# Summed products and their norms by block of tokens, and gathering ahead of the down product, in a two-part transformer kernel

### What does this kernel compute?

```python
# first network, per layer
x = layer_norm(alpha * x + gate * mixer(modulate(x)), ln_g[layer, 0], ln_b[layer, 0])
# experts: the top 2 of 16 for each token, in one group of 4
ys = (silu(xb @ w_gate[e]) * (xb @ w_up[e])) @ w_down[e]
x = layer_norm(alpha * x + gate * scatter(ys * weight), ln_g[layer, 1], ln_b[layer, 1])

# second network, per layer (mixers: pool, stick breaking, s5, pool)
def rms_norm(x, g):
    return x * lax.rsqrt(jnp.mean(x * x, axis=-1, keepdims=True) + EPS) * g
h = h + mixer(rms_norm(h, mix_norm_g[i]))
h = h + memory_cross_attention(rms_norm(h, xa_norm_g[i]), mem_n, xa_wq[i], xa_wkv[i], xa_wo[i])
u = causal_conv(rms_norm(h, ffn_norm_g[i]) @ w_up)
val, gate = jnp.split(u, 2, axis=-1)
h = h + (silu(gate) * val) @ w_down
# at the end
return rms_norm(h, final_norm_g)
```

### What does the change do?

The last two units of a summed product go block by block: both units over the two banks of block 0, then both over those of block 1, so that each block's sum ends by itself (`to_tokens_last`). This holds for the mLSTM's output, every `out_product` and the feed-forward's down product. Adding, squaring, root and scaling are done for each block of tokens as it is ready, rows in halves of 512 channels; the mean and epsilon move into the root's activation, and the squares' discarded output goes into the tile of the normed rows. One split of a weight unit that used to be made ahead at the end of such a product is left to the part behind. Gains alternate between two tiles so that they are loaded earlier. The result leaves in two transfers.

In the expert layers the gathering is put ahead of the down product on TensorE, ScalarE and VectorE; on VectorE the product of silu and up, and the split of the down product's banks, go ahead of one low part each. The one-hot rows go behind the low parts of the gate weights, and the router's product waits for each block.

```diff
+            def to_tokens_last(parts_of, *key):
+
+                last_two = []
+                for t in range(TT):
+                    for i in range(2):
+                        if t == 0:
+                            last_two.append((*parts_of(i), len(new.units) - 1))
+                        w, src, k0, n = last_two[i]
+                        for h in range(2):
+                            b = 2 * t + h
+                            for k in range(2):
+                                last = mm(banks[b][:, :], src[:, k0 + k, t * P:(t + 1) * P],
+                                          w[:, k, h * 512:(h + 1) * 512], False, i == 1 and k == 1)
+                            if i:
+                                last.then_inc(sums.sem, sums.up(*key, b))
+                            else:
+                                last.then_inc(sums.sem, sums.up())
+                        if t == TT - 1:
+                            new.units[n]["taken"] = sums.n
...
             def out_product(w, src, *key):
-                for s in range(4):
+                def unit(s):
                     v = take((*key, s), rows_of(w, 2 * s, 2))
                     pe.wait_ge(vector.sem, vector.at(*key))
-                    to_tokens(v, src, 2, s == 0, s == 3, 2 * s, *key)
+                    return v
+
+                for s in range(2):
+                    to_tokens(unit(s), src, 2, s == 0, False, 2 * s, *key)
+                to_tokens_last(lambda i: (unit(2 + i), src, 2 * (2 + i)), *key)
...
                 b = next_bank(*key, "router")
                 for t in range(TT):
+                    pe.wait_ge(vector.sem, vector.at(*key, "modulated", t, 4))
                     for k in range(KD):
                         last = mm(banks[b][:, t * NE:(t + 1) * NE], MO.H[:, k, t * P:(t + 1) * P], WR[:, k, :],
...
                         up("up", u + 1)
                     if u == NU - 2:
                         sums.named(*key, "last_up")
-                    if u >= 0:
-                        down(u)
                     p = (u + 3) // 2
                     if 2 * p < NU:
                         gather(p, range(4) if u % 2 else range(4, KD))
-                        if u % 2 == 0:
-                            for n in range(2 * p, min(2 * p + 2, NU)):
-                                places(n)
+                    if u >= 0:
+                        down(u)
+                    if 2 * p < NU and u % 2 == 0:
+                        for n in range(2 * p, min(2 * p + 2, NU)):
+                            places(n)
...
                 for s in range(KF // 2):
@@ -1141,8 +1178,7 @@
                     if s >= 2:
                         down(s - 2)
                 sums.named("ffn_last_up", layer)
-                down(KF // 2 - 2)
-                down(KF // 2 - 1)
+                to_tokens_last(lambda i: unit(KF // 2 - 2 + i), "ffn_y", layer)
...
-            load_gain(("final",), A["final_norm_g_2"], "ffn", DEPTH2 - 1, "rows", 1)
-            gp.wait_ge(vector.sem, vector.at("result"))
-            load("out", out.rearrange("(t p) n -> p t n", p=P), X[:, :, :])
-            gp.wait_ge(landed["out"], 16)
+            for t in range(TT):
+                gp.wait_ge(vector.sem, vector.at("final", "rows", t, 4))
+                load("out", out[t * P:(t + 1) * P, :], X[:, t, :])
+            gp.wait_ge(landed["out"], 16 * TT)
...
-            def rms_scalar(src, *key):
-                c = STAT[:, 32:34]
+            def rms_scalar(src, squares, *key, after=None):
+
                 for t in range(TT):
-                    act(RT[:, :], src[:, t, :], ACT.Square, *key, "square", t, acc=c[:, t:t + 1])
-                sc.wait_ge(vector.sem, vector.at(*key, "mean"))
-                act(c, c, ACT.Sqrt, *key, "sqrt")
+                    c = STAT[:, 32 + t:33 + t]
+                    if after is not None:
+                        sc.wait_ge(vector.sem, vector.at(*after(t)))
+                    act(squares(t), src[:, t, :], ACT.Square, *key, "square", t, acc=c)
+                    act(c, c, ACT.Sqrt, *key, "sqrt", t, bias=STAT[:, 36:37], scale=1.0 / D)
...
             def out_product(*key):
-                for s in range(4):
+                for s in range(3):
                     high_ahead((*key, s))
...
                             high_ahead((*key, "up", u + 1, j))
+                    p = (u + 3) // 2
+                    if 2 * p < NU:
+                        gather(p, range(4) if u % 2 else range(4, KD))
                     if u >= 0:
                         for j in range(2):
                             high_ahead((*key, "down", u, j))
@@ -1487,9 +1536,6 @@
...
-            def rms_rows(*key, after):
-                sc.wait_ge(vector.sem, vector.at(*after))
-                rms_scalar(X, *key)
+            def rms_rows(xn, *key, after):
+                rms_scalar(X, lambda t: xn[:, t, :], *key, after=after)
+
+            def added(*key):
+
+                return lambda t: ("add", *key, 2 * t + 1)
...
-                    stt(X[:, t, :], X[:, t, :], STAT[:, 2 * t:2 * t + 1], ROWG[:, :], ALU.subtract, ALU.mult)
-                    stt(X[:, t, :], X[:, t, :], STAT[:, 4 + t:5 + t], ROWB[:, :], ALU.mult, ALU.add,
-                        *rows_key, "rows", t)
+                    for k in range(0, KD, 4):
+                        s = slice(k * P, (k + 4) * P)
+                        stt(X[:, t, s], X[:, t, s], STAT[:, 2 * t:2 * t + 1], ROWG[:, s], ALU.subtract, ALU.mult)
+                        stt(X[:, t, s], X[:, t, s], STAT[:, 4 + t:5 + t], ROWB[:, s], ALU.mult, ALU.add,
+                            *rows_key, "rows", t, k)
...
-            def rms(src, dst, gain, *key):
-                c = STAT[:, 32:34]
-                ve.wait_ge(scalar.sem, scalar.at(*key, "square", TT - 1))
-                ts(c, c, 1.0 / D, RMS_EPS, ALU.mult, ALU.add, *key, "mean")
-                ve.wait_ge(scalar.sem, scalar.at(*key, "sqrt"))
+            def rms(t, src, dst, gain, *key):
+
+                c = STAT[:, 32 + t:33 + t]
+                ve.wait_ge(scalar.sem, scalar.at(*key, "sqrt", t))
                 recip(c, c)
-                for t in range(TT):
+                for k in range(0, KD, 4):
+                    s = slice(k * P, (k + 4) * P)
                     if gain is None:
-                        ts(dst[:, t, :], src[:, t, :], c[:, t:t + 1], None, ALU.mult, None, *key, "rows", t)
+                        ts(dst[:, t, s], src[:, t, s], c, None, ALU.mult, None, *key, "rows", t, k)
                     else:
-                        ve.wait_ge(rowg_landed, rowg_value(*gain))
-                        stt(dst[:, t, :], src[:, t, :], c[:, t:t + 1], ROWG[:, :], ALU.mult, ALU.mult,
-                            *key, "rows", t)
+                        tile, landing, value = gain_of(gain)
+                        ve.wait_ge(landing, value)
+                        stt(dst[:, t, s], src[:, t, s], c, tile[:, s], ALU.mult, ALU.mult, *key, "rows", t, k)
...
-            def add_acc(sum_key, *key):
+            def add_and_norm(sum_key, key, dst, *norm_key):
+
                 for t in range(TT):
                     for h in range(2):
                         s, b = slice(h * 512, (h + 1) * 512), 2 * t + h
                         ve.wait_ge(sums.sem, sums.at(*sum_key, b))
                         tt(X[:, t, s], X[:, t, s], banks[b][:, :], ALU.add, "add", *key, b)
+                    if t == TT - 1:
+                        vector.named("end", *key)
+                    rms(t, X, dst, norm_key, *norm_key)
...
                 for u in range(-1, NU):
                     p = (u + 3) // 2
-                    if u % 2 and 2 * p < NU:
-                        one_hot(p)
                     if u + 1 < NU:
                         for j in range(2):
                             low_ahead((*key, "gate", u + 1, j))
+                    if u % 2 and 2 * p < NU:
+                        one_hot(p)
                     if u < 0 and layer == 1:
                         ve.wait_ge(landed["mem"], 16)
-                        rms(MO.mem, MO.mem, None, "mem")
+                        for t in range(TT):
+                            rms(t, MO.mem, MO.mem, None, "mem")
                     if u >= 0:
                         ve.wait_ge(scalar.sem, scalar.at(*key, "hid_high", u))
                         split_low(MO.HID, banks[bank_of(*key, "turned", u)][:, :].rearrange("p (k s) -> p k s", k=4),
                                   1.0, *key, "hid", u)
                     if u + 1 < NU:
-                        for j in range(2):
-                            low_ahead((*key, "up", u + 1, j))
+                        low_ahead((*key, "up", u + 1, 0))
                         ve.wait_ge(scalar.sem, scalar.at(*key, "gate", u + 1))
                         ve.wait_ge(sums.sem, sums.at(*key, "up", u + 1))
                         sil, n = MO.SIL[(u + 1) % 2], (u + 1) % 4
```

(130 more changed lines are left out.)

2 lines of the change are left out of this document (removed).

### What does the profiler show before the change?

The page is one execution under the profiler, slowest core; times in us unless marked ns, Lnnn a source line. Parts: engine busy times, 40 slices in busy tenths (PEclk is TensorE's granted clock), DMA queues, the critical chain, the costliest instruction groups (busy, mean ns, idle before and its releaser), DMA issues.

```text
span 3620.8 us, 41275 instructions
## 1 busy us (share of the span) xinstructions
PE 3084.5 (85%) x16752; PEld 2624.5 (72%) x16752; DVE 2158.1 (60%) x2861; ACT 1476.5 (41%) x1687; POOL 133.3 (4%) x174
## 2 busy tenths in 40 slices
PE   7888979999968779999778998798945778997898
PEld 6666567777757567777667987688933367996797
DVE  2233176667763368888755664546669944665465
ACT  0111045555522236666534545545520024553454
POOL 1000000000000000000000000000005500000000
PEclk9899989999979779999889999899967899998999
DMA  8443447777743347887543553234520143554353
GB/s 275 152 141 117 154 171 256 257 260 273 257 152 125 105 151 271 274 273 267 197 144 113 186 169 128 76 128 152 191 82 24 58 133 117 171 181 155 112 185 105
DMA packets 373470, 610.24 MB, mean 169 GB/s; under 512 B 9600, under 2 KB 232848, under 8 KB 373152
## 3 DMA queue, kind: packets, MB, share of 16 engines
q1 hardware_dynamic: 367328, 585.14, 47.8%
q0 software_dynamic: 5952, 22.46, 1.7%
HBM read 606.51 MB, written 1.05 MB: 168 GB/s over the span
## 4 chain that ended last, share of the span: by engine, by line
PE 65%; DVE 17%; ACT 7%; issue 6%; DMA 4%; POOL 0%; DVEq 0%; ACTq 0%; POOLq 0%
PE bank L501 15%; PE bank L498 14%; PE bank L500 14%; PE bank L499 14%; DVE ARENA L1827 5%; PE bank L551 5%; ACT parts L1297 3%; DMA ring<-in_moe_w_gate 3%; DVE ARENA L1839 2%; DVE ARENA_R L1839 2%; PE bank L506 2%; PE bank L825 1%; PE bank L754 1%; DVE parts L1814 1%; ACT ARENA L1305 1%
## 5 line engine op out<-in xcount | busy, mean ns | idle before, releaser
L1814 DVE TENSOR_TENSOR parts<-ring,parts 128x2048 fp32r<-128x2048 f32 x448 | 1022.5, 2290 | 644.7 <-ACT parts L1297 644.2
L1297 ACT CAST parts<-ring 128x2048 fp32r<-128x2048 f32 x448 | 848.4, 1903 | 436.9 <-PE bank L500 376.5
L498 PE MATMUL bank<-parts,ARENA_R 128*128 128x512 f32 x1616 | 639.3, 396 | 15.3 <-DVE ARENA_R L1839 15.1
L498 PE MATMUL bank<-ARENA_R,parts 128*128 128x256 f32 x2112 | 604.7, 286 | 51.1 <-DVE ARENA_R L1839 24.0
L499 PE MATMUL bank<-parts,ARENA_R 128*128 128x512 f32 x1616 | 632.8, 392 | 0.0
L500 PE MATMUL bank<-parts,ARENA_R 128*128 128x512 f32 x1616 | 632.6, 391 | 0.0
L499 PE MATMUL bank<-ARENA_R,parts 128*128 128x256 f32 x2112 | 602.4, 285 | 0.0
L500 PE MATMUL bank<-ARENA_R,parts 128*128 128x256 f32 x2112 | 602.1, 285 | 0.0
L498 PEld LDWEIGHTS bank<-ARENA_R,parts 128*128 128x128 f32 x2112 | 410.5, 194 | 58.2 <-DVE ARENA_R L1839 26.9
L499 PEld LDWEIGHTS bank<-ARENA_R,parts 128*128 128x128 f32 x2112 | 410.5, 194 | 1.3
L500 PEld LDWEIGHTS bank<-ARENA_R,parts 128*128 128x128 f32 x2112 | 410.2, 194 | 0.0
(11 more groups left out here) (157 smaller groups left out, 3019.4 us busy)
## 6 DMA issues: line engine op xcount, KB each, us to landing
ring<-in_ffn_w_up SPq DMA_DIRECT2D x88, 1024.0 KB, 5.2
ring<-in_moe_w_gate SPq DMA_DIRECT2D x76, 1024.0 KB, 5.5
ring<-in_moe_w_up SPq DMA_DIRECT2D x76, 1024.0 KB, 6.1
ring<-in_moe_w_down SPq DMA_DIRECT2D x76, 1024.0 KB, 5.0
ring<-in_w_ada SPq DMA_DIRECT2D x56, 1024.0 KB, 5.1
ring<-in_ffn_w_down SPq DMA_DIRECT2D x44, 1024.0 KB, 4.9
ring<-in_xa_wkv SPq DMA_DIRECT2D x32, 1024.0 KB, 5.6
ring<-in_a_w_in SPq DMA_DIRECT2D x16, 1024.0 KB, 5.5
```

The costliest lines, as they stand in the source:

```text
L498: eng.matmul(o, l.hi, r.hi, start=start, stop=False)
L1297: eng.copy(p[:, 0, 0:size], w).then_inc(hi.sem, 1)
L1814: eng.tensor_tensor(p[:, 1, 0:size], w, p[:, 0, 0:size].bitcast(F32), ALU.subtract) \
```

### How fast was the old version?

| | before |
|---|---|
| time, median of 3 runs | 3619.16 us |
| profiled execution: its own time, span | 3622.56, 3620.8 us |
| mean granted TensorE clock | 0.921 of full |
| busy: TensorE, VectorE, ScalarE | 85%, 60%, 41% |
| chain of waits by engine | TensorE 65%, VectorE 17%, ScalarE 7%, issue 6%, DMA 4% |
| high part of a 1 MB unit (ScalarE), low part (VectorE) | 1.90, 2.29 us, 448 of each |
| experts, 560 to 1000 and 1360 to 1790 us: DMA | 257 and 265 GB/s |
| the same: TensorE busy | 403 of 440 and 398 of 430 us |
| the same: VectorE busy | 309 of 440 and 345 of 430 us |

### What happened to the run time?

The kernel now needs 0.64% less time.

The changed kernel takes 3597.49 us, the median of 4 runs (3596.38 to 3597.93), against 3620.53 us before beside it. The ratio is 0.9936, 95% interval 0.9921 to 0.9952: 23 us faster. The prediction said 3548 us, 3505 to 3590, so the direction was right and the size was about a third of the 71 us forecast.

A forecast was written before the change was run, and what follows sets the result against it. TensorE sets the pace, 85% of the span. Boundaries 48 us, LayerNorms about 5 each and about 7 elsewhere make 65; experts add 10: 3619 less 75 is 3544, taken as 3548 us, 3505 to 3590 in 8 of 10.

The forecast's parts named there:

- nine boundaries of 5.3 us: Ends of one mixer, four cross-attention and four feed-forward products: block order saves 5.3 us at each, 48 us.
- The size of one boundary: Layer 3 cross-attention's end: 11.4 us from last matmul to next product falls to 6.1 us, so 5.3 us go.
- The parts priced up to the third group of transposes: After a boundary's last matmul: one add 0.70, one square 1.16, root and reciprocal about 0.4, half a row 0.7 us.
- The transposes and splits behind: Rest of a boundary's chain before the next product: two transpose groups about 1.8 us, splits 1.3 us.
- The split pulled back costs little, since the first product covers it: Weight split moved behind the norm at a product's end: costs little, hidden by the next part's first product; no size given.
- The two LayerNorms behind plain output products: Norms following plain output products: about 5 us saved at each.
- half rows and half output elsewhere: Places other than the nine boundaries and two LayerNorms: about 7 us saved in all.
- Experts: Expert layers: gathering's 59.8 us wait (34 times) goes, a new wait of about 1.7 us comes; 10 us gained.
- What TensorE gains may be waited out for weights: Expert layers: weights stream at 257 to 265 GB/s, so TensorE's gain may become waiting for them; no separate size.

### Why was the prediction right in direction and wrong in size?

**What makes the kernel faster is that the last two weight units of a summed product go block by block, ahead of norms made by block.** With that order alone undone the kernel took 3620.0 us, ratio to the kernel before 0.9996; with it 3597.5. No run separates norms by block, half rows, early gains and the result in two transfers from each other, so what each gives beside the order isn't shown. The gain is 23 us and not 71 because only five of the nine boundaries stood exposed, because one of the others lost 9 us, and because the experts' part gives nothing in sum.

**Step that failed: nine boundaries of 5.3 us.** The prediction took the end of one cross-attention, where TensorE stood 6.4 us before the transposes and the next product came 11.4 us behind the last matmul, and counted it nine times, 48 us. The second network without the end of its feed-forward 2 gave 22 us, that end lost 9, and the tail gave 4. The trace of before already had where TensorE stood and where it didn't:

- Five of the nine were so exposed: four cross-attentions ahead of their feed-forward, and feed-forward 0 ahead of stick-breaking. Each took 11.5 to 11.8 us before and 7.3 us after, 21.6 us less in all. Not all of it stayed: 48 matmuls further on the five were 18.3 us ahead. At the last two a stretch of 6.8 us at half clock lay wholly in the stand before the change; now half of it falls on the product behind, whose first 48 matmuls take 7.4 us in place of 5.9.
- Behind stick-breaking TensorE works on the memory's keys and values first; the wait for the memory's parts there fell from 12.4 to 8.7 us.
- Behind feed-forward 1 the recurrence's parameters set the time: the transposes came 5.4 us earlier, and the first product behind them only 1.6 us (43.9 us behind the last matmul in place of 45.5).
- Behind feed-forward 2 the key projection of layer 3 came first and hid the whole norm: TensorE went from the last matmul to that product without a stand. There was nothing to win, and 9 us were lost.
- Behind feed-forward 3 comes only the last norm: from 15.1 to 11.2 us behind the last matmul.

**The size of one boundary.** 4.3 us were won on average and not 5.3. The block order has a price too: the last unit's low part is needed half a unit sooner, and TensorE waited 0.9 us for it in each of the four feed-forwards, where it didn't wait before. The parts priced up to the third group of transposes were right: forecast 3.0 us, measured 3.3. The transposes and splits behind were priced as a chain of 1.8 and 1.3 us. But VectorE works in program order, and four low splits of 0.7 us, 3.1 us, all stood behind block 1's rows, which ended 4.0 us after the last matmul.

**"The split pulled back costs little, since the first product covers it": wrong at one place.** At the end of feed-forward 2 the norm wasn't urgent and the split was. Behind the norm's adds and rows, the low part of the second key unit came late; TensorE stood 4.8 us, and at half clock the next 48 matmuls took 8.6 us in place of 5.9. With that split put ahead again in this place alone the part took 87.1 us in place of 93.5.

**The two LayerNorms behind plain output products: right.** Forecast 5 us each, measured 5.1 and 4.7 from the end of the sum to the router's first product. The forecast of 7 us for half rows and half output elsewhere came near too: 2.8 and 3.2 us around the starts of the two pool mixers and 3.9 behind the last matmul. What it had no term for: the norm behind the experts of layer 1, with the pool mixer's start, took 2.6 us more.

**Experts: mechanism right, sum off, and for a reason not foreseen.** The forecast was a new wait of about 1.7 us per block, VectorE's 0.7 us product, 2.29 us low part and 0.88 us copy less 2.2 us of gathering. It measured 1.98 us. Against it stood an old wait of 59.8 us in 34 times, a mean of 1.76, and 10 us of gain were counted. They don't follow: 34 waits of 1.7 us are 57.8 us and leave 2. The mean hid two kinds: 2.3 to 2.9 us in eleven blocks of layer 0 with a conditioning unit between them, and 1.3 to 1.4 us in nearly all others. So layer 0 won 20 us and layer 1 lost 22. With the old order back in both layers the kernel took 3599.3 us, with it back in layer 1 alone 3578.5, against 3597.5 with the change. About 13 of layer 0's 20 us are clock: its time at half clock fell from 48 to 22 us, and each us at half clock loses half of one. Layer 1 also lost 0.9 us in about every second block, nine times, where the low part of a second gate unit comes too late, and some 7 us by the clock (39 us at half clock in place of 24).

**"What TensorE gains may be waited out for weights": it wasn't.** With the two copies put ahead of the low part on VectorE, and nothing else, the kernel took 3533.1 us, ratio 0.9750 to the kernel before; the wait fell from 1.98 to 0.07 us, and weights then came at 287 and 278 GB/s. By an estimate some 18 of the 64 us are clock: the two expert layers' time at half clock fell from 61 to 25 us, and each us of it loses about half of one. One short pair of copies behind one long low part cost 64 us.

The low part itself is as long before and after, 2.29 us for 2,048 elements of two float32 tensors; only its place was changed. The Trainium skill, "VectorE: DVE Perf Modes", the section on the perf-mode tier table, has 2293 ns for `tensor_tensor` in float32 at that size, with no faster mode. The trace agrees.

On the clock: in the trace of the changed kernel the stand behind feed-forward 2 goes from 3239.0 to 3243.8 us, and the granted clock fell to half at 3243.2 and stayed there for 6.8 us. The Trainium skill, "TensorE: Matmul & The Clock Gate", the part on the clock gate, says that the clock is granted by how busy TensorE has just been. This stretch agrees, and so do the expert blocks of layer 0, where shorter waits went with less half clock.

### What carries over to other kernels?

Before a gap's saving is multiplied by the number of like places, look at each in the trace: what does TensorE do right behind the last matmul, and does that need the result? Where an early independent product covers the gap there is nothing to win, and moving the covered work ahead takes time from what is urgent. Where a mean wait is the ground of a sum, see whether it is one kind of block or two. And when an operation is moved ahead on one engine, move the short operations that free its buffers ahead of the long ones on the others: that was worth 64 us here, three times the change itself.

### What did the runs show of the hardware?

Short stands can cost more than their length. In the experts of layer 0, waits of 2.3 to 2.9 us in eleven blocks became 2.0 us, and the time at half clock went from 48 to 22 us; with the old order back in both layers it was 51 us again. With the copies ahead of the low part, no stand from 560 to 950 and from 1320 to 1690 us was over 0.9 us, and the granted clock was 1.00 to two digits in the windows over both expert stages.

A shorter stand isn't always a saving of clock. At the end of the cross-attentions in layers 2 and 3 of the second network TensorE stood 6.4 us before the change, the half clock ended within the stand, and the next product ran at full clock. With the change the stand is split in two of 2.4 and 2.1 us, and the next product starts with 3.4 to 3.6 us at half clock.

Parts of the program that don't differ and ran at full clock repeated to 0.1 us in all eight traces (177.4 and 176.9 us). Parts with stretches at half clock didn't: one in stick-breaking took 150.5 us with 31 us at half clock and 153.0 with 38, in two kernels that don't differ there. So a part timed between the same two matmuls separates causes that the whole time, with runs of one kernel up to 16 us apart, doesn't, if the time at half clock is read beside it.
